# Reciprocals of the softmax sums on VectorE instead of a logarithm and an exponential on ScalarE

## The edit

In `ho`, ScalarE took the logarithm of the 64 partitions of sums from PSUM into `rl`, and then exp(-x) of that onto the 64 partitions where the output lies; VectorE multiplied the output by it. In `xl`, ScalarE did the same on 128 partitions in `rlx`, and VectorE multiplied the two probability tiles. Now VectorE takes the reciprocal of the sums straight from PSUM into `rl` or `rlx`, ahead of the same multiplications. The waits move with it, and the bank of the cross-attention sums is freed by the reciprocal. ScalarE has no part in the two jobs any more.

```diff
--- before.py
+++ after.py
@@ -417,7 +417,7 @@
                 xs(h + 1)
             else:
                 slot(2, 1)
-            P.add("xl", bank=P.pool(), frees=("xln.act",), h=h, **b)
+            P.add("xl", bank=P.pool(), frees=("xr.dve",), h=h, **b)
             slot(1, 1)
 
     def residual(kind, ws, ci, gain):
...
@@ -951,14 +951,6 @@
                     else:
                         e.wait_ge(S["qk.pe"], j.n + 1)
                     e.activation(PT[:, j.n % 4, j.c:512], bank[:, j.c:512], AF.Exp).then_inc(S["ex.act"], 1)
-                elif j.kind == "ho":
-                    lo, oo = (64, 0) if j.h % 2 == 0 else (0, 64)
-                    e.wait_ge(S["pv.pe"], j.at)
-                    if j.n:
-                        e.wait_ge(S["ho.dve"], j.n)
-                    e.activation(rl[lo:lo + 64, :], bank[lo:lo + 64, :], AF.Ln).then_inc(S["hln.act"], 1)
-                    e.wait_ge(S["hln.act"], j.n + 1)
-                    e.activation(rl[oo:oo + 64, :], rl[lo:lo + 64, :], AF.Exp, scale=-1.0).then_inc(S["ho.act"], 1)
                 elif j.kind == "ga":
                     e.wait_ge(S["ga.pe"], j.n + 1)
                     e.activation(sp_tok[:, :], bank[:, 0:256], AF.Exp, scale=-1.0).then_inc(S["ga.act"], 1)
@@ -1012,13 +1004,6 @@
                     if j.n >= 4:
                         e.wait_ge(S["xp.dve"], j.n - 3)
                     e.activation(PTx[:, j.n % 4, :], bank[:, :], AF.Exp, scale=1.0 / 16).then_inc(S["xs.act"], 1)
-                elif j.kind == "xl":
-                    e.wait_ge(S["xl.pe"], j.n + 1)
-                    if j.n:
-                        e.wait_ge(S["xp.dve"], 2 * j.n)
-                    e.activation(rlx[:, :], bank[:, :], AF.Ln).then_inc(S["xln.act"], 1)
-                    e.wait_ge(S["xln.act"], j.n + 1)
-                    e.activation(rlx[:, :], rlx[:, :], AF.Exp, scale=-1.0).then_inc(S["xl.act"], 1)
                 elif j.kind == "up":
                     e.wait_ge(S["up.pe"], j.n + 1)
                     if j.n >= 2:
@@ -1135,8 +1120,12 @@
                     e.tensor_tensor(bank[:, na:nb], bank[:, na:nb], t5b[:, j.h, off:off + nb - na],
                                     ALU.add).then_inc(S["t5.dve"], 1)
                 elif j.kind == "ho":
-                    oo = 0 if j.h % 2 == 0 else 64
-                    e.wait_ge(S["ho.act"], j.n + 1)
+                    lo, oo = (64, 0) if j.h % 2 == 0 else (0, 64)
+                    e.wait_ge(S["pv.pe"], j.at)
+                    if j.n:
+                        e.wait_ge(S["ho.dve"], j.n)
+                    e.reciprocal(rl[oo:oo + 64, :], bank[lo:lo + 64, :]).then_inc(S["hr.dve"], 1)
+                    e.wait_ge(S["hr.dve"], j.n + 1)
                     e.tensor_tensor(mixT[oo:oo + 64, j.h // 2, :], bank[oo:oo + 64, :], rl[oo:oo + 64, :],
                                     ALU.mult).then_inc(S["ho.dve"], 1)
                 elif j.kind == "gq":
@@ -1224,7 +1213,11 @@
                     else:
                         e.tensor_tensor(xs, bank[:, :], xr, ALU.add).then_inc(S[j.kind + ".dve"], 1)
                 elif j.kind == "xl":
-                    e.wait_ge(S["xl.act"], j.n + 1)
+                    e.wait_ge(S["xl.pe"], j.n + 1)
+                    if j.n:
+                        e.wait_ge(S["xp.dve"], 2 * j.n)
+                    e.reciprocal(rlx[:, :], bank[:, :]).then_inc(S["xr.dve"], 1)
+                    e.wait_ge(S["xr.dve"], j.n + 1)
                     for mt in range(2):
                         e.tensor_tensor(big[:, 2 * j.h + mt, :], PTx[:, (2 * j.n + mt) % 4, :], rlx[:, :],
                                         ALU.mult).then_inc(S["xp.dve"], 1)
```

More of the change, by code:

```diff
@@ L610, in build @@
                 "ssq.act lnv.act rstd.act qp.act kp.act vp.act gp.act vg.act lr.act ga.act sp.act rp.act mt.act "
-                "ex.act hln.act ho.act gb.act gk.act gd.act gln.act gr.act gs.act kx.act vx.act wk.act vw.act xs.act xln.act xl.act "
+                "ex.act gb.act gk.act gd.act gln.act gr.act gs.act kx.act vx.act wk.act vw.act xs.act "
                 "up.act fsq.act fln.act fr.act "
                 "const.dve t5c.dve start.dve xn.dve norm2.dve qp.dve kp.dve ks.dve gp.dve vg.dve gm.dve top.dve "
-                "gate.dve t5.dve ho.dve gq.dve gc.dve gr.dve gn.dve ge.dve gf.dve kx.dve vx.dve wk.dve vw.dve op.dve xp.dve xo.dve ones.dve up.dve "
+                "gate.dve t5.dve hr.dve ho.dve gq.dve gc.dve gr.dve gn.dve ge.dve gf.dve kx.dve vx.dve wk.dve vw.dve op.dve xr.dve xp.dve xo.dve ones.dve up.dve "
                 "dn.dve fin.dve "
```

## The computation

```python
o_a = moba_attention(qa, ka, va, rp_table)      # 8 heads of 64; each query sees its own block
                                                # and its 3 best past blocks of 256 keys
x = x + jnp.concatenate([o_a, o_g], axis=-1) @ w_out[l]
h = rms_norm(x, norm_xattn[l])
s = jnp.einsum('bthd,bmhd->bhtm', qx, kx).astype(jnp.float32) * (X_HEAD_DIM ** -0.5)   # 4 heads
p = jax.nn.softmax(s, axis=-1).astype(vx.dtype)
ox = jnp.einsum('bhtm,bmhd->bthd', p, vx).reshape(B, T, D_MODEL)
x = x + ox @ w_xo[l]
h = rms_norm(x, norm_mlp[l])
x = x + jnp.square(jax.nn.relu(h @ w_up[l])) @ w_down[l]
```

## Baseline

| what | value |
|---|---|
| time, median of 3 executions | 2228.22 us (2227.87 to 2235.17) |
| profiled execution: its own time | 2232.19 us |
| profiled execution: span of its slowest core | 2230.6 us |
| TensorE busy | 2045.6 us, 92% |
| VectorE busy | 1112.1 us, 50% |
| ScalarE busy | 1030.4 us, 46% |
| GpSimd busy | 150.1 us, 7% |
| granted TensorE clock, by core | 0.975 to 0.981 |
| chain that ended last | TensorE 73%, DMA 9%, VectorE 6%, ScalarE 6%, issue 6% |

### One profiled run, no edit

The page is one execution under the profiler, slowest core; times in us unless marked ns, Lnnn a source line. Parts: engine busy times, 40 slices in busy tenths (PEclk is TensorE's granted clock), DMA queues, the critical chain, the costliest instruction groups (busy, mean ns, idle before and its releaser), DMA issues.

```text
span 2230.6 us, 35995 instructions; the slowest of 8 cores (2214.4 to 2230.6 us)
## 1 busy us (share of the span) xinstructions
PE 2045.6 (92%) x10576; PEld 983.6 (44%) x10784; DVE 1112.1 (50%) x2103; ACT 1030.4 (46%) x2197; POOL 150.1 (7%) x247
## 2 busy tenths in 40 slices
PE   5877889989999999999899998999999999999898
PEld 2433344444444444444444444444454444444443
DVE  4465345553554635446366535556355544445434
ACT  3453254434555456554443444444555436554312
POOL 2000001000000000000000000000000000000000
PEclk9899999999999999999999999999999999999999
DMA  9879859998487632336234632336233352334343
GB/s 191 146 143 209 167 94 183 185 220 214 104 202 188 207 131 87 123 107 227 102 124 151 216 134 99 129 123 219 95 113 138 137 189 90 131 112 144 114 151 114
DMA packets 98243, 331.91 MB, mean 149 GB/s; under 512 B 7480, under 2 KB 57032, under 8 KB 70544
## 3 DMA queue, kind: packets, MB, share of 16 engines
q0 software_dynamic: 78544, 243.62, 42.8%
q1 hardware_dynamic: 19520, 85.98, 11.3%
HBM read 331.75 MB, written 50.33 MB: 171 GB/s over the span
## 4 chain that ended last, share of the span: by engine, by line
PE 73%; DMA 9%; DVE 6%; ACT 6%; issue 6%; ACTq 0%; SPq 0%; DVEq 0%; POOLq 0%
PE pbank L882 18%; PE pbank L874 17%; PE pbank L717 8%; PE pbank L755 4%; PE pbank L845 4%; PE pbank L853 4%; PE pbank L765 4%; PE pbank L866 4%; PE pbank L721 4%; DMA sb_wsl<-w_in 2%; DMA wcopy<-sb_VA 2%; PE pbank L711 2%; DMA sb_wsl<-w_up 1%; DVE sb_hAC L1081 1%; DMA sb_wsl<-w_out 1%
## 5 line engine op out<-in xcount | busy, mean ns | idle before, releaser
L953 ACT ACTIVATE sb_PT<-pbank 128x512 bf16<-128x512 f32 (+3 forms) x640 | 327.9, 534 | 418.1 <-DVE pbank L1135 337.0
L874 PE MATMUL pbank<-sb_hAC,sb_wsl 128*128 128x512 bf16 (+2 forms) x2077 | 447.7, 360 | 15.0 <-DVE sb_hAC L1081 6.6
L874 PEld LDWEIGHTS pbank<-sb_hAC,sb_wsl 128*128 128x128 bf16 x2112 | 196.7, 98 | 225.5 <-issue 22.9
L882 PE MATMUL pbank<-sb_wsl,sb_big 128*128 128x512 bf16 x1124 | 268.5, 381 | 11.3 <-DVE sb_big L1234 5.4
L1222 DVE SCALAR_TENSOR_TENSOR sb_x<-pbank,sb_stat,sb_x 128x512 f32<-128x512 f32 x256 | 191.2, 748 | 164.5 <-PE pbank L882 162.3
L1234 DVE TENSOR_TENSOR sb_big<-sb_rtmp 128x512 bf16<-128x512 bf16 x256 | 108.7, 425 | 302.6 <-ACT sb_rtmp L1026 302.2
L1026 ACT ACTIVATE sb_rtmp<-pbank 128x512 bf16<-128x512 f32 x256 | 152.1, 597 | 176.4 <-PE pbank L874 168.2
L755 PE MATMUL pbank<-sb_QTx,sb_KTx 73*128 73x512 bf16 (+3 forms) x640 | 224.4, 352 | 4.4 <-ACT sb_rlx L1019 1.5
L765 PE MATMUL pbank<-sb_PT,sb_VA 128*128 128x512 bf16 (+3 forms) x603 | 209.9, 350 | 10.8 <-ACT sb_PT L953 10.5
L882 PE MATMUL pbank<-sb_kmT,sb_big 128*128 128x512 bf16 x876 | 206.2, 380 | 1.2
L717 PE MATMUL pbank<-sb_hAC,sb_wsl 128*128 128x512 bf16 x781 | 183.4, 389 | 20.6 <-DMA sb_wsl<-w_in 17.5
(11 more groups left out here) (161 smaller groups left out, 2274.6 us busy)
## 6 DMA issues: line engine op xcount, KB each, us to landing
sb_wsl<-wcopy POOLq DMA_DIRECT2D x139, 1024.0 KB, 5.3
sb_kmT<-wcopy POOLq DMA_DIRECT2D x43, 1024.0 KB, 5.4
wcopy<-sb_wsl SPq DMA_DIRECT2D x18, 1024.0 KB, 8.0
out<-sb_x SPq DMA_DIRECT2D x32, 512.0 KB, 6.6
sb_x<-x SPq DMA_DIRECT2D x28, 512.0 KB, 9.1
sb_xt<-x SPq DMA_DIRECT2D x27, 512.0 KB, 6.0
sb_wsl<-w_in POOLq DMA_DIRECT2D x13, 1024.0 KB, 22.5
sb_wsl<-w_up POOLq DMA_DIRECT2D x12, 1024.0 KB, 16.3
```

Source lines behind the costliest of these rows:

```text
L874: i = e.matmul(bank[:, c0:c1], wk[:, k, cb * 128:(cb + 1) * 128], hAC[:, HC, k, c0:c1], start=k == 0, stop=k == 7)
L882: i = e.matmul(bank[:, :], big[:, k, tsl], wk[:, k, :], start=k == 0, stop=k == 7)
L953: e.activation(PT[:, j.n % 4, j.c:512], bank[:, j.c:512], AF.Exp).then_inc(S["ex.act"], 1)
```

## Measured

Change in run time: +5.3%.

| what | before | after |
|---|---|---|
| time, median | 2228.22 us | 2396.0 us (5 executions, 2345.81 to 2597.53) |
| ratio of comparable executions, 95% interval | | 1.053 (1.0507 to 1.0553) |
| core 1: span | 2215.1 us | 2339.8 us |
| core 1: TensorE busy, waits of TensorE summed | 2058.1, 147.9 us | 2094.8, 236.1 us |
| core 1: VectorE, ScalarE busy | 1111.9, 1030.7 us | 1431.9, 920.0 us |

The change makes the kernel slower by 5.3%, about 118 us.

A forecast was written before the change was run, and what follows sets the result against it. TensorE was taken to bound the kernel throughout, busy for 92% of the span. Sum: 2228 + 28 (cross attention) + 32 (attention) + 5 (mixing product's wait) - 8 (ScalarE) = 2285 us, 8 times in 10 between 2236 and 2350.

The forecast's parts named there:

- ScalarE's relief: Whole kernel: taking 96 pairs of passes, 117 us in all, from ScalarE gives back about 8 us.
- A division costs about five plain passes: VectorE's new reciprocals: assumed 3.4 us each, about five 0.69 us passes; 96 of them add 330 us of work.
- Most of a 3.4 us block is hidden: Attention: three score tiles ahead and six rotating banks hide most; 0.5 us for each of 64 heads, +32 us.
- Cross attention, 3.5 us for each of 8 groups: Before the output product: the wait grows by 2.2 us plus backlog, taken as 3.5 us a group, +28 us.
- a head costs VectorE about what TensorE needs between two heads: Cross attention: a head takes 4.8 us of VectorE, so nothing hides the last one before the output product.
- rival case: Whole kernel: reciprocal is one 0.69 us pass, each chain 0.5 us shorter, time near 2218 us; no separate chance given.

## Looking back

### Why the prediction was right in direction and wrong in size

The kernel with the change is 5.3% slower (interval 5.07 to 5.53%), about 2346 us, and the median of 2396.0 us, whose size is explained with the result, lies outside the range of 2236 to 2350 us. Forecast were 2285 us, that is 2.6% slower. The direction and the cause were right: a reciprocal of 512 columns holds VectorE for 3.355 us, and VectorE works in order. What reaches TensorE was put at half its size. On core 1 the span grew by 125 us against a forecast of 57. Of the 68 us between them, 23 are waits of TensorE that were put too low (88 us came, 65 were forecast), 37 are a slower TensorE, for which the sum had no term, and 8 are a gain from ScalarE's relief that doesn't show.

**A division costs about five plain passes, 3.4 us: right.** It was an assumption, and the trace has 3355 ns beside 689 ns, 4.9 passes. The Trainium skill, page "VectorE: DVE Perf Modes", section "First, the fixed hardware budget", says that the reciprocal is an iterative divide with a repeat count of 8. If the count of 8 meant eight plain passes of 0.689 us, it would be 5.5 us, an estimate from that page, and the trace doesn't bear that out. VectorE's busy time grew by 320 us, as forecast (330 us).

**"Most of a 3.4 us block is hidden; I take 0.5 us for each of 64 heads", +32 us: this is the step that failed.** With the attention heads alone on VectorE the kernel took 2.96% longer, +65 us or 1.0 us a head. On core 1 that is 43 us of new waits, 0.7 us a head, and 16 us in which TensorE is busy for longer. The argument looked only at the attention's own look-ahead, three score tiles and six banks. But everything that stands behind the reciprocal in VectorE's queue comes late, and TensorE waits for it in many small places. With the attention heads alone on VectorE, the waits for the linear attention's product ahead of a transpose went from 3.8 to 14.6 us, those for the MLP's squares from 6.5 to 11.7 us, and those for the residual adds from 6.5 to 21.7 us; the wait for the heads' own last product only from 2.7 to 6.2 us.

**Cross attention, 3.5 us for each of 8 groups, +28 us: too small as well.** With the cross-attention heads alone on VectorE the kernel took 2.02% longer, +45 us or 5.6 us a group. The wait in front of the output product grew by only 6 to 7 us in all. The missing part is a wait that the prediction didn't list: an attention score waits for the bank of sums that the reciprocal is still reading, 18.9 us in 7 times on core 1, 1.5 us before. The premise that a head costs VectorE about what TensorE needs between two heads is roughly so: in one group on core 1 before, the products that sum the exponentials start 7.1, 6.4 and 4.4 us apart.

**No term for TensorE's clock: missing.** Of the growth on core 1, 37 us are TensorE itself, busy for 2094.8 us instead of 2058.1 with the same products in the same order. The granted clock fell from 0.979 to 0.962 of 2.4 GHz. Clock lost is (1 - granted clock) times the span. Over the six kernels that were compared it goes with the waits, though not strictly: 116 us of waits with 24 us of clock lost, 148 with 47, 183 with 63, 191 with 57, 236 with 89, 314 with 132. From the least to the most waits, TensorE busy rises by 0.47 us for each us of wait (2032 to 2125 us over 116 to 314 us). The Trainium skill, page "TensorE: Matmul & The Clock Gate", section "HAM oscillation — how this bites in real kernels", describes this for waits on DMA: TensorE comes out of the wait at the lower clock. Here the same is seen for a wait on VectorE: after one of 4.00 us the granted clock was 0.50 for some 6 us. That the waits cause the slower clock is read from their order in the trace and from the relation above; it wasn't tested by keeping TensorE busy through the waits.

**"ScalarE's relief gives back about 8 us": it doesn't show.** With ScalarE's 96 pairs of passes put back, and nobody waiting for them, the changed kernel took 1.0534 of the time before (1.0472 to 1.0597) against 1.053; that interval alone doesn't exclude 8 us, but cores 0 to 3 took no longer either. There is something to gain beside it. With plain copies in place of the reciprocals, and so with the new order but 0.69 us passes, the kernel took 0.9754 of the time before, 55 us less; a kernel before with the same numbers in its arrays took 0.9982 (0.9957 to 1.0007), so the data explain at most 10 us of it. The likely source is that VectorE no longer stands in its queue for ScalarE, as it did for 179 us before. It wasn't separated from the shorter chain of a head (0.69 us instead of 1.22 us), nor from ScalarE's relief, which was tried only with the long reciprocals in place. The forecast's rival case (a one-pass reciprocal, 2218 us) had the direction of that and a fifth of its size.

**The main cause, then:** the length of the pass, not its place. The change as a whole is the sum of -55 us from the new place with a short pass and about +173 us from 96 passes of 3.355 us instead of 0.689 us. Occupation of VectorE is enough to cost that much: with the kernel before and a spare reciprocal behind every multiplication, so that no head was served later by its own division, the time was 10.8% longer. But the heads' own chains have a part in the change. Of the 88 us of new waits on core 1, about 34 are for the heads' own work: 25 for the bank of sums that the reciprocal still reads, 9 for the heads' last products. Nearly all the others that grew are for other work of VectorE. VectorE was held, by the new passes and by standing ahead of them and of the multiplications, for 111 us with the copies, 179 in the kernel before, 355 with the change and 484 with the spare reciprocals. Against the copies that is 68, 244 and 372 us more, and the times were 55, 173 and 295 us longer: 0.7 to 0.8 us for each us. It is no constant of the kernel: against the kernel before, the cross-attention heads alone cost 45 us for 44 us of hold, the attention heads alone 65 us for 122. How the 55 us divide between the freed queue, the shorter chain of a head and ScalarE's relief stays open.

### What to carry to other kernels

Before moving work to an engine that runs in order and is only half busy, price the longest single hold in its queue and name every customer of TensorE that stands behind it; here each us of hold cost 0.5 to 1.0 us, although VectorE had half its time free. Count standing for another engine as a hold too: with the work moved and its length taken out (copies that don't divide), the kernel was 2.5% faster. And where TensorE is the limit, add to each us of new wait the clock that goes with it.

### What the runs showed of the hardware

- A RECIPROCAL on VectorE of 512 f32 columns takes 3355 ns on 64 partitions and 3354 ns on 128, from PSUM, and 3340 and 3344 ns from a broadcast column in SBUF. A plain copy of the same shapes takes 688 and 689 ns. Neither the number of partitions nor the source changes it by more than 0.5%; the number of columns was not varied.
- ScalarE's pair for the same result, a logarithm and an exponential, takes 1.22 us on 64 partitions and 1.23 us on 128. As arithmetic it is nearly three times faster than VectorE's division.
- A TensorE that is busy for 87 to 94% of the span still changes its clock with its waits: 0.989 with 116 us of waits in 2157 us, 0.946 with 314 us in 2448 us.
